# Cutting the next tile's RMSNorm into pieces between a tile's matmuls, in a four-layer diffusion backbone

## Chip, cores, metric

One Trainium2 chip, all 8 cores. Each core works on two context sequences and one latent sequence of its own with all the weights; the cores don't talk to each other. The metric is the device time of the slowest core, in microseconds.

## What is computed

A trunk of four layers over 2560 tokens per core (2 x 256 context, 2048 latent) with 1024 channels. Each layer has a mixer sub-layer and an MLP sub-layer. Both begin with an RMSNorm and a shift and scale, which is the part that this change moves:

```python
def rms_norm(x, g):
    xf = x.astype(jnp.float32)
    y = xf * lax.rsqrt(jnp.mean(xf * xf, axis=-1, keepdims=True) + EPS)
    return (y * g.astype(jnp.float32)).astype(x.dtype)

def modulate(h, shift, scale):
    return h * (1.0 + scale) + shift

def sq_relu_mlp(h, w1, w2):
    return jnp.square(jax.nn.relu(h @ w1)) @ w2

# odd layers, mixer: three projections of the normed tokens
a, gate, z = _split(h @ w_in, CONV_IN_SIZES)
u = a * jax.nn.sigmoid(gate)
```

Even layers mix tokens by attention, odd layers by a 31-tap convolution on u and a multi-scale pooling of z. All is returned in float32; matmul operands are bf16.

## The kernel before

The residual x stays in SBUF, channels on partitions: 8 blocks k of 128 channels, 5 tiles t of 512 tokens. There are no tiles of a framework: `op(engine, fn, reads, writes)` emits one instruction group and the semaphore waits that its resources need. Each engine runs its instructions in the order in which they were emitted, and that order is the order of the Python calls. Waits on its own earlier results are emitted too, except on TensorE. PSUM has 8 banks of 128x512 float32; `balloc` takes the first of a free list and `bfree` puts a bank back at its end, as soon as its last reader has been emitted.

**A norm** (`norm_tile`, from L468; 8 x 128 channels of one tile). For each k ScalarE squares x into one of two buffers sq (L473) and TensorE adds it up over the partitions with a matmul against a constant matrix (L475), all eight into one bank. ScalarE turns the bank into rstd by Ln (L478) and Exp with factor -0.5 (L481). Then, for each k, VectorE multiplies x by rstd into one of two buffers tmp (L484) and ScalarE applies scale and shift and writes the bf16 operand h (L486). The buffers tmp are also those of the MLP's ReLU and of the convolution layer's sigmoid.

**The MLP** (`mlp`, L497). The hidden width, 4096, is cut into 8 groups g of 512. The normed tokens of all 5 tiles are kept in `hbuf`. `h1stage` computes for one (g, t) four column blocks c: 8 matmuls into a bank (L519), ReLU on ScalarE into tmp (L524), square on VectorE into one of two h1 buffers (L527). `outstage` computes for one (g, t) eight output groups j of 4 matmuls (L546), each with a residual add on VectorE into x (L493). The norms are made during g = 0: that of tile 0 ahead of all, that of tile t + 1 at the end of `h1stage` of tile t. The order of calls is

```python
            h1stage(0)
            for k in range(len(seq)):
                if k + 1 < len(seq):
                    h1stage(k + 1)
                outstage(k)
```

so that the output block of tile t - 1 follows the norm of tile t + 1. I write h1(t) for `h1stage` of g = 0 and tile t.

**The convolution layer's projections** (`conv_layer`). For each tile and each of four column blocks c: 8 matmuls for a and 8 for the gate (L1223), sigmoid of the gate on ScalarE into tmp (L1228), product on VectorE (L1232), 8 matmuls for z (L1241), evacuated by ScalarE (L1248). The norm of tile t + 1 is emitted whole ahead of tile t's projections, into the other of two operand buffers. The taps of the convolution follow after tile 4. Attention layers have a norm of their own, at L756 to L772, which the change doesn't touch.

Of the kernel before, what the change touches and what calls it, by code (L numbers as in the profile page):

```python
# [15 lines left out]
NT = 5  # L16
TS = 512
# [225 lines left out]
def build_program():  # L243
# [26 lines left out]
    with es:  # L270
# [58 lines left out]
        def balloc():  # L329
            if pool_sel[0] == "side":  # L330
                assert side_free, "out of side PSUM banks"
                return side_free.pop(0)
            assert bank_free, "out of PSUM banks"
            return bank_free.pop(0)

        def bfree(b):
            if b in SIDE_POOL and pool_sel[0] == "side":
                side_free.append(b)
            else:
                bank_free.append(b)  # L340
# [123 lines left out]
        def dv(l, which, k, g):  # L464
            c = dcol(l, which, k, g)
            return der[:, c:c + 1]

        def norm_tile(l, half, t, dest, DEST):  # L468
# [13 lines left out]
            for k in range(8):  # L482
# [4 lines left out]
                                                           bias=dv(l, half * 3 + 1, k, grp), scale=dv(l, half * 3 + 0, k, grp)),  # L487
                   reads=(TMP[ti], DER), writes=(DEST,))

        def resid_add(l, half, j, t, b):  # L490
            grp = 0 if t == 0 else 1
            xs = x[:, j, t * TS:(t + 1) * TS]
            op("dve", lambda e: e.scalar_tensor_tensor(out=xs, in0=banks[b][:, :], scalar=dv(l, half * 3 + 2, j, grp),  # L493
                                                       in1=xs, op0=ALU.mult, op1=ALU.add),
               reads=(BANK[b], DER, X[j][t]), writes=(X[j][t],))

        def mlp(l, next_adaln):  # L497
# [9 lines left out]
            def h1stage(k):  # L507
                g, t = seq[k]
                hi = k % 2
                if t == 0:  # L510
                    w1s[g] = ring_get(("w1", l, g))
                w1, W1, s1 = w1s[g]
                for c in range(4):
                    b_ = balloc()

                    def pe(e, c=c, b_=b_):
# [11 lines left out]
                                                                    op=ALU.mult), reads=(TMP[ti],), writes=(H1[hi],))  # L528
                if t == NT - 1:
                    ring_done(s1)  # L530
                if g == 0 and t + 1 < NT:
                    norm_tile(l, 1, t + 1, hbuf[:, :, (t + 1) * TS:(t + 2) * TS], H[t + 1])

            def outstage(k):
                g, t = seq[k]
# [651 lines left out]
        def conv_layer(l):  # L1187
# [24 lines left out]
            norm_tile(l, 0, 0, hts[0], HTs[0])  # L1212
            for t in range(NT):
                ht, HT = hts[t % 2], HTs[t % 2]
                if t + 1 < NT:
                    norm_tile(l, 0, t + 1, hts[(t + 1) % 2], HTs[(t + 1) % 2])
                for c in range(4):
                    ba = balloc(); bg = balloc()
                    for (bk, wt, WR) in ((ba, ga, GA), (bg, gg, GG)):
                        def pe(e, bk=bk, wt=wt, c=c, ht=ht):  # L1220
# [24 lines left out]
                    for (s_, t0_, n) in segs_of_tile(t):  # L1245
# [2 lines left out]
                        op("act", lambda e, bz=bz, c=c, p0=p0, c0=c0, n=n: e.activation(out=zpad[:, c, p0:p0 + n], in_=banks[bz][:, c0:c0 + n], func=AF.Identity),  # L1248
                           reads=(BANK[bz],), writes=(Z[c],))
                    bfree(bz)  # L1250
            rst["limit"] = rst["got"] + 2
            for s_ in (sa, sg, sz):
                ring_done(s_)
# [395 lines left out]
```

How the kernel before makes its waits and increments, by code:

```python
    def _wait(self, eng, ev):  # L73
        if ev is None:
            return
        sem, val, src = ev
        if src == "pe" and eng.name == "pe":
            return
        k = id(sem)
        if eng.seen.get(k, 0) >= val:
            return
        eng.seen[k] = val
        eng.h.wait_ge(sem, val)
# [19 lines left out]
    def op(self, ename, fn, reads=(), writes=()):  # L103
        eng = self.E[ename]
        if eng.count >= SEM_LIMIT:
            eng.new_sem()
        self._deps(eng, reads, writes)
        ins = fn(eng.h)
        eng.count += 1
        ins.then_inc(eng.sem, 1)
        ev = (eng.sem, eng.count, ename)
        self._record(ev, reads, writes)
        return ev
# [1 line left out]
    def dma(self, qname, dsem, out, in_, reads=(), writes=()):  # L115
        q = self.Q[qname]
        self._deps(q, reads, writes)
        if dsem.last is not None:
            self._wait(q, dsem.last)
        if dsem.count + 16 > SEM_LIMIT:
            dsem.sem = self.alloc_sem("dma")
            dsem.count = 0
        ins = q.h.dma_start(out=out, in_=in_)
        dsem.count += 16
        ins.then_inc(dsem.sem, 16)
        ev = (dsem.sem, dsem.count, "dma")
        dsem.last = ev
        self._record(ev, reads, writes)
        return ev
```

## Time and profile before

| | us |
|---|---|
| timed runs, median (2 runs, 6399.52 to 6425.94) | 6412.73 |
| the profiled execution, its own time | 6108.65 |
| its span on the slowest core (5) | 6107.6 |
| spans of all cores | 6087.9 to 6107.6 |
| busy: TensorE, VectorE, ScalarE | 4746.5, 2905.7, 2423.0 |

The profile is of one execution on the chip, read on its slowest core. Times in rows are in microseconds from the start of the span, unless marked ns. PE is the matmul part of TensorE, PEld its weight loads, DVE is VectorE, ACT ScalarE. In a timeline, consecutive like instructions are one row with their count; behind it, in brackets, how long the engine had been idle before and what released it. Ends of matmuls are modelled, and a row of them runs 0.16 into the next. PEclk is the share of full clock granted to TensorE.

### The profile page before, as it was taken

The page shows a single profiled execution, that of the slowest core. Times are in us where ns is not written, and L with a number is a line of the kernel's source. Part 1 is how long each engine was busy: PE and PEld are TensorE (multiplying, and loading weights), DVE is VectorE, ACT ScalarE, POOL GpSimd, SP SyncE. Part 2 cuts the span into 40 slices and gives each one's busy share as a digit, 9 for nine tenths or more (in the row PEclk, how much of TensorE's full clock was granted, in tenths as well). Part 3 has the DMA queues.
Part 4 walks back from the last instruction along what each step waited for, and adds up shares of the span by engine and source line. Part 5 has one row for each costly group of instructions (what it writes and reads, how often), then busy time and mean ns, then how long its engine had stood idle before and what let it go on. Part 6 is the DMA issues. An engine that isn't in the chain of part 4 may idle for free.

```text
span 6107.6 us, 73738 instructions; the slowest of 8 cores (6087.9 to 6107.6 us)
## 1 busy us (share of the span) xinstructions
PE 4746.5 (78%) x22302; PEld 2010.9 (33%) x22302; DVE 2905.7 (48%) x4329; ACT 2423.0 (40%) x4104; POOL 79.5 (1%) x154
## 2 busy tenths in 40 slices
PE   1456677769998887699964767777799987859998
PEld 0123232214443433244421322222344434324443
DVE  1332345436564454366634415444565635436666
ACT  1335767752113423411133385776411152243113
POOL 0000000000000000000000000000000000000000
PEclk9578888879998988799975998988899988879998
DMA  6211010002221000132321100001122200011111
GB/s 143 39 30 32 8 35 1 8 14 56 56 56 30 8 1 1 28 63 56 60 50 31 22 18 1 1 1 21 28 56 56 42 16 8 1 27 21 35 28 69
DMA packets 35548, 191.90 MB, mean 31 GB/s; under 512 B 3936, under 2 KB 6304, under 8 KB 14944
## 3 DMA queue, kind: packets, MB, share of 16 engines
q0 software_dynamic: 21600, 157.30, 13.9%
q1 hardware_dynamic: 13568, 29.89, 1.5%
q8 instruction: 195, 3.19, 0.2%
q14 instruction: 185, 1.52, 0.1%
HBM read 332.27 MB, written 12.19 MB: 56 GB/s over the span
## 4 chain that ended last, share of the span: by engine, by line
PE 67%; ACT 13%; DVE 8%; issue 6%; DMA 5%; another core or an unknown queue 2%; ACTq 0%; DVEq 0%; SPq 0%; POOLq 0%
PE bank L519 17%; PE bank L546 17%; PE bank L625 7%; PE bank L598 5%; PE bank L1302 4%; PE bank L735 4%; DMA ring<-wstream 4%; ACT pt L611 3%; PE bank L1389 3%; PE bank L1093 3%; PE bank L1223 2%; ACT arena L486 2%; ACT sq L473 1%; PE bank L475 1%
## 5 line engine op out<-in xcount | busy, mean ns | idle before, releaser
L493 DVE SCALAR_TENSOR_TENSOR x<-bank,der,x 128x512 f32<-128x512 f32 x1712 | 1231.4, 748 | 280.2 <-PE bank L1093 122.4
L519 PE MATMUL bank<-arena,ring 128*128 128x512 bf16 x5120 | 1153.7, 384 | 101.8 <-ACT arena L486 101.8
L546 PE MATMUL bank<-arena,ring 128*128 128x512 bf16 x5120 | 1149.0, 383 | 19.7 <-ACT ft L524 10.9
L611 ACT ACTIVATE pt<-bank,negc 128x512 bf16<-128x512 f32 (+3 forms) x1760 | 962.3, 644 | 381.7 <-PE bank L598 258.3
L524 ACT ACTIVATE ft<-bank 128x512 f32<-128x512 f32 x640 | 382.1, 597 | 1792.4 <-PE bank L519 1709.6
L527 DVE TENSOR_TENSOR arena<-ft 128x512 bf16<-128x512 f32 x640 | 443.1, 692 | 779.3 <-ACT ft L524 776.0
L625 PE MATMUL bank<-pt,arena 128*128 128x512 bf16 (+3 forms) x1760 | 642.6, 367 | 208.4 <-ACT pt L611 204.2
L598 PE MATMUL bank<-arena 128*128 128x512 bf16 (+3 forms) x1760 | 654.7, 376 | 168.5 <-ACT arena L1106 89.7
L519 PEld LDWEIGHTS bank<-arena,ring 128*128 128x128 bf16 x5120 | 503.9, 99 | 724.0 <-issue 142.2
L546 PEld LDWEIGHTS bank<-arena,ring 128*128 128x128 bf16 x5120 | 503.7, 99 | 641.2 <-issue 54.2
L645 DVE TENSOR_TENSOR arena<-bank,ft 64x512 bf16<-64x512 f32 (+1 forms) x192 | 115.2, 600 | 779.4 <-ACT ft L644 764.7
L625 PEld LDWEIGHTS bank<-pt,arena 128*128 128x128 bf16 x1760 | 175.1, 99 | 714.7 <-issue 679.6
L735 PE MATMUL bank<-arena,ring 128*128 128x512 bf16 x1104 | 271.2, 405 | 122.8 <-ACT arena L772 122.8
L484 DVE TENSOR_TENSOR ft<-x,rstd 128x512 f32<-128x512 f32 x240 | 163.3, 691 | 314.9 <-ACT rstd L481 269.7
L1302 PE MATMUL bank<-arena,ring 128*128 128x512 bf16 (+1 forms) x1488 | 281.8, 351 | 40.1 <-DVE ring L1281 37.3
L598 PEld LDWEIGHTS bank<-arena 128*128 128x128 bf16 x1760 | 177.1, 101 | 247.3 <-issue 211.7
L475 PE MATMUL bank<-sq,onesm 128*128 128x512 bf16 x240 | 114.7, 492 | 168.7 <-ACT sq L473 142.6
L1093 PE MATMUL bank<-arena,ring 128*128 128x512 bf16 x640 | 217.1, 421 | 35.7 <-DVE ft L1069 15.4
L1389 PE MATMUL bank<-arena,ring 128*128 128x512 bf16 x640 | 165.4, 427 | 101.1 <-ACT arena L1376 101.1
L1281 DVE TENSOR_TENSOR ring<-ident_sb,params_sb 128x3968 bf16<-128x3968 bf16 x48 | 204.1, 4288 | 69.6 <-PE bank L1302 69.6
L486 ACT ACTIVATE arena<-ft,der 128x512 bf16<-128x512 f32 x240 | 195.2, 813 | 47.3 <-DVE ft L484 27.5
L473 ACT ACTIVATE sq<-x 128x512 bf16<-128x512 f32 x240 | 138.4, 621 | 190.3 <-DMA ring<-wstream 171.8
(150 smaller groups left out, 3111.3 us busy)
## 6 DMA issues: line engine op xcount, KB each, us to landing
ring<-wstream POOLq DMA_DIRECT2D x150, 1024.0 KB, 9.1
x<-xT SPq DMA_DIRECT2D x8, 1280.0 KB, 47.0
yT<-ft SPq DMA_DIRECT2D x40, 256.0 KB, 2.1
rope_t<-ropeA SPq DMA_DIRECT2D x8, 512.0 KB, 4.1
ropeB_all<-ropeB SPq DMA_DIRECT2D x8, 128.0 KB, 2.9
ockvT<-ft SPq DMA_DIRECT2D x2, 256.0 KB, 7.3
okT<-ft SPq DMA_DIRECT2D x2, 256.0 KB, 11.9
ov<-ft SPq DMA_DIRECT2D x2, 256.0 KB, 18.0
```

What stands on the lines that cost most here:

```text
L493: op("dve", lambda e: e.scalar_tensor_tensor(out=xs, in0=banks[b][:, :], scalar=dv(l, half * 3 + 2, j, grp), in1=xs, op0=ALU.mult, op1=ALU ...
L519: ins = e.matmul(banks[b_][:, :], lhsT=w1[:, kc * 512 + c * 128:kc * 512 + c * 128 + 128], rhs=hbuf[:, kc, t * TS:(t + 1) * TS], start=(kc ...
L524: op("act", lambda e, b_=b_, ti=ti: e.activation(out=tmp[ti][:, :], in_=banks[b_][:, :], func=AF.Relu), reads=(BANK[b_],), writes=(TMP[ti],))
L527: op("dve", lambda e, c=c, ti=ti: e.tensor_tensor(out=h1[hi][:, c, :], in0=tmp[ti][:, :], in1=tmp[ti][:, :], op=ALU.mult), reads=(TMP[ti], ...
L546: ins = e.matmul(banks[b_][:, :], lhsT=w2[:, c * 1024 + j * 128:c * 1024 + j * 128 + 128], rhs=h1[hi][:, c, :], start=(c == 0), stop=(c == 3))
L598: ins = e.matmul(banks[sbk][:, 0:n], lhsT=g["k"], rhs=g["q"], start=True, stop=(g["mask"] is None), skip_group_check=True)
L611: op("act", lambda e, sbk=sbk, n=n, pi=pi: e.activation(out=pt[pi][:, 0:n], in_=banks[sbk][:, 0:n], func=AF.Exp, bias=negc[:, 0:1], scale= ...
L625: op("pe", lambda e, g=g, pi=pi, n=n, c0=c0, f=(gi == 0), la=last, ob=ob: e.matmul(banks[ob][:, c0:c0 + n], lhsT=g["v"], rhs=pt[pi][:, 0:n ...
L735: ins = e.matmul(banks[bk][0:ncol, :], lhsT=wt[:, kc * 512 + col0:kc * 512 + col0 + ncol], rhs=ht[:, kc, :], start=(kc == 0), stop=(kc == 7))
L1093: ins = e.matmul(banks[b0][:, :], lhsT=wt[:, kc * 512 + jj * 128:kc * 512 + jj * 128 + 128], rhs=srcs[i](tok), start=(i == 0), stop=(i == ...
L1302: ins = e.matmul(banks[cb[c]][:, 0:n], lhsT=dg[:, tap * 128:(tap + 1) * 128], rhs=upad[:, c, p0 + tap - 15:p0 + tap - 15 + n], start=(tap ...
L1389: ins = e.matmul(banks[b0][:, :], lhsT=wt[:, kc * 512 + jj * 128:kc * 512 + jj * 128 + 128], rhs=hc[:, kc, :], start=(kc == 0), stop=(kc = ...
```

## The change

A generator, `norm_gen`, emits the same instructions as `norm_tile`, and stops after every second square and sum, after Exp, and after every fourth apply. In `h1stage` with g = 0, and in the projections of the convolution layer, two steps of it are taken ahead of each column block c. So squares and sums 0 to 3 stand ahead of c = 0, 4 to 7 ahead of c = 1, Ln, Exp and the applies 0 to 3 ahead of c = 2, the applies 4 to 7 ahead of c = 3. The norm's bank is given back ahead of c = 2. The norm of tile 0 is emitted as before. A second new function, `drive`, isn't called.

```diff
--- before.py
+++ after.py
@@ -487,6 +487,42 @@
                                                            bias=dv(l, half * 3 + 1, k, grp), scale=dv(l, half * 3 + 0, k, grp)),
                    reads=(TMP[ti], DER), writes=(DEST,))
 
+        def norm_gen(l, half, t, dest, DEST):
+            grp = 0 if t == 0 else 1
+            tokx = slice(t * TS, (t + 1) * TS)
+            b = balloc()
+            for k in range(8):
+                op("act", lambda e, k=k: e.activation(out=sq[k % 2][:, :], in_=x[:, k, tokx], func=AF.Square),
+                   reads=(X[k][t],), writes=(SQ[k % 2],))
+                op("pe", lambda e, k=k: e.matmul(banks[b][:, :], lhsT=onesm[:, :], rhs=sq[k % 2][:, :], start=(k == 0),
+                                                 stop=(k == 7), skip_group_check=True),
+                   reads=(SQ[k % 2], CONST), writes=(BANK[b],))
+                if k % 2 == 1:
+                    yield
+            op("act", lambda e: e.activation(out=rstd[:, :], in_=banks[b][:, :], func=AF.Ln, bias=epst[:, 0:1], scale=1.0),
+               reads=(BANK[b], CONST), writes=(RSTD,))
+            bfree(b)
+            op("act", lambda e: e.activation(out=rstd[:, :], in_=rstd[:, :], func=AF.Exp, scale=-0.5), reads=(RSTD,), writes=(RSTD,))
+            yield
+            for k in range(8):
+                ti = k % 2
+                op("dve", lambda e, k=k, ti=ti: e.tensor_tensor(out=tmp[ti][:, :], in0=x[:, k, tokx], in1=rstd[:, :], op=ALU.mult),
+                   reads=(X[k][t], RSTD), writes=(TMP[ti],))
+                op("act", lambda e, k=k, ti=ti: e.activation(out=dest[:, k, :], in_=tmp[ti][:, :], func=AF.Identity,
+                                                           bias=dv(l, half * 3 + 1, k, grp), scale=dv(l, half * 3 + 0, k, grp)),
+                   reads=(TMP[ti], DER), writes=(DEST,))
+                if k % 4 == 3:
+                    yield
+
...
         def resid_add(l, half, j, t, b):
             grp = 0 if t == 0 else 1
             xs = x[:, j, t * TS:(t + 1) * TS]
@@ -510,7 +546,13 @@
                 if t == 0:
                     w1s[g] = ring_get(("w1", l, g))
                 w1, W1, s1 = w1s[g]
+                ng = None
+                if g == 0 and t + 1 < NT:
+                    ng = norm_gen(l, 1, t + 1, hbuf[:, :, (t + 1) * TS:(t + 2) * TS], H[t + 1])
                 for c in range(4):
+                    if ng is not None:
+                        for _ in range(2):
+                            next(ng, None)
                     b_ = balloc()
 
                     def pe(e, c=c, b_=b_):
@@ -528,8 +570,9 @@
                                                                     op=ALU.mult), reads=(TMP[ti],), writes=(H1[hi],))
                 if t == NT - 1:
                     ring_done(s1)
-                if g == 0 and t + 1 < NT:
-                    norm_tile(l, 1, t + 1, hbuf[:, :, (t + 1) * TS:(t + 2) * TS], H[t + 1])
+                if ng is not None:
+                    for _ in ng:
+                        pass
 
             def outstage(k):
                 g, t = seq[k]
@@ -1212,9 +1255,11 @@
             norm_tile(l, 0, 0, hts[0], HTs[0])
             for t in range(NT):
                 ht, HT = hts[t % 2], HTs[t % 2]
-                if t + 1 < NT:
-                    norm_tile(l, 0, t + 1, hts[(t + 1) % 2], HTs[(t + 1) % 2])
+                ng = norm_gen(l, 0, t + 1, hts[(t + 1) % 2], HTs[(t + 1) % 2]) if t + 1 < NT else None
                 for c in range(4):
+                    if ng is not None:
+                        for _ in range(2):
+                            next(ng, None)
                     ba = balloc(); bg = balloc()
                     for (bk, wt, WR) in ((ba, ga, GA), (bg, gg, GG)):
                         def pe(e, bk=bk, wt=wt, c=c, ht=ht):
@@ -1248,6 +1293,9 @@
                         op("act", lambda e, bz=bz, c=c, p0=p0, c0=c0, n=n: e.activation(out=zpad[:, c, p0:p0 + n], in_=banks[bz][:, c0:c0 + n], func=AF.Identity),
                            reads=(BANK[bz],), writes=(Z[c],))
                     bfree(bz)
+                if ng is not None:
+                    for _ in ng:
+                        pass
             rst["limit"] = rst["got"] + 2
             for s_ in (sa, sg, sz):
                 ring_done(s_)
```

ScalarE's queue in the MLP of layer 0, around h1(1). Before (L524 is ReLU; L473, L478, L481, L486 the norm of tile 2):

```order
L524 ACTIVATE ft<-bank 128x512 x4
L473 ACTIVATE sq<-x 128x512 x8
L478 ACTIVATE rstd<-bank,epst 128x512
L481 ACTIVATE rstd<-rstd 128x512
L486 ACTIVATE arena<-ft,der 128x512 x8
```

And with the change (L566 is ReLU; L495, L502, L505, L511 the norm of tile 2):

```order
L495 ACTIVATE sq<-x 128x512 x4
L566 ACTIVATE ft<-bank 128x512
L495 ACTIVATE sq<-x 128x512 x4
L566 ACTIVATE ft<-bank 128x512
L502 ACTIVATE rstd<-bank,epst 128x512
L505 ACTIVATE rstd<-rstd 128x512
L511 ACTIVATE arena<-ft,der 128x512 x4
L566 ACTIVATE ft<-bank 128x512
L511 ACTIVATE arena<-ft,der 128x512 x4
L566 ACTIVATE ft<-bank 128x512
L495 ACTIVATE sq<-x 128x512 x4
```

The squares were eight in a row behind the four ReLUs. Now a ReLU stands between the two halves of them, and the ReLUs of c = 2 and c = 3 stand behind four applies each.

TensorE's queue there, h1(0), the norm of tile 1, h1(1), the norm of tile 2, the output block of tile 0 and h1(2), before:

```order
L519 MATMUL bank<-arena,ring 128x512 x32
L475 MATMUL bank<-sq,onesm 128x512 x8
L519 MATMUL bank<-arena,ring 128x512 x32
L475 MATMUL bank<-sq,onesm 128x512 x8
L546 MATMUL bank<-arena,ring 128x512 x32
L519 MATMUL bank<-arena,ring 128x512 x32
```

And with the change, from h1(0) to the first four sums and eight matmuls of h1(2) (L497 is the sum, L561 h1, L589 the output block):

```order
L561 MATMUL bank<-arena,ring 128x512 x8
L497 MATMUL bank<-sq,onesm 128x512 x4
L561 MATMUL bank<-arena,ring 128x512 x24
L497 MATMUL bank<-sq,onesm 128x512 x4
L561 MATMUL bank<-arena,ring 128x512 x8
L497 MATMUL bank<-sq,onesm 128x512 x4
L561 MATMUL bank<-arena,ring 128x512 x24
L589 MATMUL bank<-arena,ring 128x512 x32
L497 MATMUL bank<-sq,onesm 128x512 x4
L561 MATMUL bank<-arena,ring 128x512 x8
```

The four sums that stood with the others behind h1(1) now stand ahead of it, and the next four behind its first eight matmuls; the output block follows h1 directly.

ScalarE's queue in convolution layer 1, the norm of tile 2 and the projections of tile 1 to c = 1, before (L1228 sigmoid, L1248 evacuation of z):

```order
L473 ACTIVATE sq<-x 128x512 x8
L478 ACTIVATE rstd<-bank,epst 128x512
L481 ACTIVATE rstd<-rstd 128x512
L486 ACTIVATE arena<-ft,der 128x512 x8
L1228 ACTIVATE ft<-bank 128x512
L1248 ACTIVATE arena<-bank 128x512
L1228 ACTIVATE ft<-bank 128x512
L1248 ACTIVATE arena<-bank 128x512
```

And with the change, from squares 4 to 7, behind c = 0, to the end of tile 1 (L1273 sigmoid, L1293 evacuation of z):

```order
L495 ACTIVATE sq<-x 128x512 x4
L1273 ACTIVATE ft<-bank 128x512
L1293 ACTIVATE arena<-bank 128x512
L502 ACTIVATE rstd<-bank,epst 128x512
L505 ACTIVATE rstd<-rstd 128x512
L511 ACTIVATE arena<-ft,der 128x512 x4
L1273 ACTIVATE ft<-bank 128x512
L1293 ACTIVATE arena<-bank 128x512
L511 ACTIVATE arena<-ft,der 128x512 x4
L1273 ACTIVATE ft<-bank 128x512
L1293 ACTIVATE arena<-bank 128x512
```

The norm stood whole ahead of the four blocks. Now its Ln, Exp and applies stand behind the evacuations of c = 0 and 1 and ahead of those of c = 2 and 3.

## Rows read from the trace of the kernel before

**Rows 1.** Page of the profile, the chain that ended last, by engine
```profile
PE 67%; ACT 13%; DVE 8%; issue 6%; DMA 5%; another core or an unknown queue 2%; ACTq 0%; DVEq 0%; SPq 0%; POOLq 0%
```

**Rows 2.** The norm's sum matmuls, L475: count, ns min/median/max; idle time before
```profile
L475 PE MATMUL bank<-sq,onesm x240: 376/582/586, 1284.1 to 5543.6; 128*128 128x512 bf16 x120
...
  ACT sq L473: 142.6, 119
```

**Rows 3.** Timeline of TensorE, MLP of layer 0: start us, us, instructions [idle<-releaser]
```profile
1299.30 9.33 PE L519 MATMUL bank<-arena,ring 128*128 128x512 bf16 x32 [9.70 <-ACT arena L486]
...
1324.64 8.61 PE L519 MATMUL bank<-arena,ring 128*128 128x512 bf16 x32 [9.70 <-ACT arena L486]
1334.71 0.90 PE L475 MATMUL bank<-sq,onesm 128*128 128x512 bf16 x2 [1.47 <-ACT sq L473]
...
1339.19 7.07 PE L546 MATMUL bank<-arena,ring 128*128 128x512 bf16 x32
1349.16 9.99 PE L519 MATMUL bank<-arena,ring 128*128 128x512 bf16 x32 [2.90 <-ACT arena L486]
1360.72 0.79 PE L475 MATMUL bank<-sq,onesm 128*128 128x512 bf16 x2 [1.57 <-ACT sq L473]
...
1375.79 7.07 PE L519 MATMUL bank<-arena,ring 128*128 128x512 bf16 x32 [1.47 <-ACT arena L486]
...
1399.49 7.07 PE L519 MATMUL bank<-arena,ring 128*128 128x512 bf16 x32 [1.37 <-ACT arena L486]
```

**Rows 4.** Timelines of ScalarE and VectorE in the same MLP
```profile
1328.17 0.60 ACT L524 ACTIVATE ft<-bank 128x512 f32<-128x512 f32 x1 [3.67 <-PE bank L519]
1328.87 0.69 DVE L527 TENSOR_TENSOR arena<-ft 128x512 bf16<-128x512 f32 x1 [5.39 <-ACT ft L524]
...
1333.46 0.60 ACT L524 ACTIVATE ft<-bank 128x512 f32<-128x512 f32 x1 [1.13 <-PE bank L519]
1333.95 4.88 ACT L473 ACTIVATE sq<-x 128x512 bf16<-128x512 f32 x8
...
1339.45 0.69 ACT L478 ACTIVATE rstd<-bank,epst 128x512 f32<-128x512 f32 x1 [0.62 <-PE bank L475]
...
1341.75 7.16 ACT L486 ACTIVATE arena<-ft,der 128x512 bf16<-128x512 f32 x8 [0.89 <-DVE ft L484]
...
1361.19 1.15 ACT L473 ACTIVATE sq<-x 128x512 bf16<-128x512 f32 x2 [0.20 <-PE bank L475]
...
1374.44 5.35 DVE L493 SCALAR_TENSOR_TENSOR x<-bank,der,x 128x512 f32<-128x512 f32 x8
```

**Rows 5.** Timeline of TensorE, projections of the convolution layer 1
```profile
1948.35 1.11 PE L475 MATMUL bank<-sq,onesm 128*128 128x512 bf16 x2 [10.22 <-ACT sq L473]
...
1953.61 4.73 PE L1223 MATMUL bank<-arena,ring 128*128 128x512 bf16 x16
...
1992.97 3.62 PE L1223 MATMUL bank<-arena,ring 128*128 128x512 bf16 x16
...
2001.61 1.89 PE L1241 MATMUL bank<-arena,ring 128*128 128x512 bf16 x8
2004.85 0.89 PE L475 MATMUL bank<-sq,onesm 128*128 128x512 bf16 x2 [1.36 <-ACT sq L473]
...
2009.69 5.69 PE L1223 MATMUL bank<-arena,ring 128*128 128x512 bf16 x16
...
2079.62 1.89 PE L1241 MATMUL bank<-arena,ring 128*128 128x512 bf16 x8
```

**Rows 6.** Timeline of ScalarE in the same stretch
```profile
1985.94 7.16 ACT L486 ACTIVATE arena<-ft,der 128x512 bf16<-128x512 f32 x8 [0.89 <-DVE ft L484]
1993.12 1.28 ACT L1228 ACT_TABLE_LOAD   x1
1994.42 0.60 ACT L1228 ACTIVATE ft<-bank 128x512 f32<-128x512 f32 x1
```

**Rows 7.** One window: us, PE, PEld, DVE, ACT, POOL busy; PEclk; DMA; GB/s
```profile
1282.00:1300.00 18.00, 5.11 (x10) 1.12 (x11) 5.44 (x8) 12.41 (x18) 0.00 (x0) 0.50 0.01 1
```

More of the change, by code:

```diff
@@ L488, in norm_tile, with drive @@
                    reads=(TMP[ti], DER), writes=(DEST,))
+        def norm_gen(l, half, t, dest, DEST):
[24 more added lines that the diff above has]
+                    yield
+        def drive(gens):
+            gens = [g_ for g_ in gens if g_ is not None]
+            while gens:
+                for g_ in list(gens):
+                    try:
+                        next(g_)
+                    except StopIteration:
+                        gens.remove(g_)
         def resid_add(l, half, j, t, b):
```

## The prediction

> **What bounds the kernel now.** First the chain that ended last: TensorE carries 67% of it and ScalarE 13% [rows 1]. So a microsecond counts where TensorE stands still, or where ScalarE holds it up. Second, the line of the norm's sum matmuls, 240 of them for 30 norms: TensorE stood 142.6 us ahead of them for the squares of ScalarE [rows 2]. The same rows show both clock levels, 582 ns for such a matmul at 1.2 GHz and 376 ns at 2.4 GHz. Third, the timelines around one MLP and one convolution layer, because the sum says nothing of what the rest of a norm does.
>
> In the MLP [rows 3] a first-layer block h1(t) is 32 matmuls, 7.07 us at 2.4 GHz (pitch 0.216, so 1.73 for one column block c of eight). At 1334.71 the sum matmuls begin, 1.47 after h1(1) ended; the next block follows at 1339.19. From there the output block (7.07) runs, and h1(2) starts at 1349.16 after 2.90 of waiting for ScalarE's last scale-and-shift. The path is thus ScalarE's: squares, Ln, Exp and eight applies. Output blocks lie beside it. From 1299.30 to the end of h1(4) (1399.49 + 7.07, less 0.16 of modelled tail) it is 107.1 us.
>
> In the convolution layer [rows 5] the norm of the next tile is ahead of the tile's own 96 projection matmuls. TensorE pays the squares, from 2003.50 to 2009.69, that is 6.2 us. The Ln, Exp and applies cost nothing: PSUM's eight banks let TensorE run on beside them, and by the fourth column block ScalarE has caught up. I take this layer for both, and the MLP of layer 0 for all four. I count from 1947.6 (first sum matmul 1948.35, less 0.76) to the end of tile 4 at 2079.62 + 1.89 = 2081.5: 133.9 us. Forty matmuls take 8.64 (2001.61 less 1992.97), so one column block of 24 takes 5.18 and a tile 20.7. At 2.4 GHz throughout the stretch would be 6.0 + 5 x 20.7 + 3 x 6.2 = 128.1; the other 5.8 are matmuls at 1.2 GHz after a pause, as the 16 that took 4.73 and 5.69 instead of 3.46.
>
> **What the change moves.** It adds and removes no arithmetic. It cuts 24 norms (4 in each of four MLPs and two convolution layers) into four pieces: squares and sums 0 to 3 ahead of block c = 0, 4 to 7 ahead of c = 1, Ln, Exp and applies 0 to 3 ahead of c = 2, applies 4 to 7 ahead of c = 3. The queues are in order, and that turns against it twice. First, a sum matmul stands directly behind its square, so TensorE waits for it as before; and squares 4 to 7 now stand behind c = 0's evacuation in ScalarE's queue, which waits for c = 0's last matmul. They can't be started early. Second, the evacuations of c = 2 and c = 3 now stand behind four and eight applies.
>
> Prices from rows. A square is 0.61 apart (8 in 4.88), its matmul starts 0.76 later, an evacuation starts 0.2 after its matmuls and the next instruction 0.49 after that; from Ln to the first apply 2.30; eight applies 7.16, 0.9 each; a residual add 0.67 (8 in 5.35); a square that waits for its buffer starts 0.47 after the matmul that frees it (1360.72 to 1361.19) [rows 3, 4]. So the second piece, from c = 0's end to c = 1's start, is 0.2 + 0.49 + 0.76 + 3 x 0.62 + 0.25 = 3.6.
>
> **MLP, one layer.** Let T be the end of c = 1. TensorE does c = 2 and 3 until 3.5, then the output block. ScalarE: evacuation 0.2, Ln 0.7, applies from 3.0, evacuation of c = 2 at 6.6, VectorE's square 7.3 and multiply 8.0, applies from 8.8 to 12.3, evacuation of c = 3 at 12.4. Banks rotate by eight, and the eighth output group takes the bank of c = 3: it waits from 9.5 until 13.2, a new wait of 3.7. The next norm's bank is that of the first output group, whose residual add stands behind the square of c = 3 and ends at 14.5. Then sum 0 at 14.5, sum 3 at 16.4, c = 0 until 18.4, the second piece 3.6, c = 1 until 23.7: the step is 23.7. Between h1(0) and h1(1) there is no output block, and it is 22.8. From the start: 10.0 to the first T, 22.8, 2 x 23.65, and 14.5 + 6.9 = 21.4 for h1(4), 101.5 in all at 2.4 GHz. The layer before had 6.7 us of slow matmuls in its h1 blocks, as 9.33 and 9.99 for 7.07. Now there are eight short groups behind sparse stretches. Bounds: none slow, 101.5, which is 5.6 less than before; all eight and h1(4)'s start slow, 8 x 1.73 + 2.9 = 16.7, so 118.2 and 11.1 more. I take 10, between them: the groups of output and c = 2 have 3.7 of slack to be slow in, c = 0 and c = 1 none. 111.5 less 107.1 is +4.4, over four layers +18.
>
> **Convolution, one layer.** T again at the end of c = 1. The evacuation of z 0.1, table load 0.6, Ln 1.9, applies 4.2 to 7.8, table load 1.30 (1993.12 to 1994.42), sigmoid of c = 2 at 9.1 [rows 6], VectorE's product 9.8 and multiply 10.5, applies 11.25 to 14.8, sigmoid of c = 3 at 14.9, z 15.4, and only now square 0 of the next norm, 15.9. TensorE was through with c = 3 at 10.4. It stands until the sum matmul at 16.65; c = 0 starts at 18.8, ends 24.0, c = 1 runs from 27.5 to 32.7. Before, a tile was 20.7 + 6.2 = 26.9. First T at 17.4; tile 4 must wait for its norm until 14.9 (it waited for nothing before), then 20.7. Sum: 17.4 + 3 x 32.7 + 35.6 = 151.1 at 2.4 GHz against 128.1. Slow matmuls: nine pauses instead of four; I take 12 instead of 5.8. 163.1 less 133.9 is +29, twice +58. Bounds: none slow, +17 a layer; 2.9 at each of nine pauses (the dearest row, 9.99 for 7.07), 26, so +43.
>
> Those table loads are now on the path, two in each T-to-T stretch. The row has 1.28 each, and the sigmoid starts 1.30 after the load, right behind it; ahead of it the applies ended at 1993.1 [rows 4, 6]. The Trainium skill (ScalarE: Activation LUTs, "What ACT_TABLE_LOAD costs") adds a drain of some 1.38 us to every switch, about 2.66 together. By the page an estimate of eight stretches with two switches would add 22 us to the loss; the trace shows no such gap, so the sum has 1.30.
>
> **The sum.** +18 and +58 are +76 us on an execution of 6108.65 (span 6107.6). Nothing else moves: VectorE's instructions are the same and its added waits are in the steps above, no DMA, weight slot or GpSimd row changes place. The timed median, 6412.73, lies 304 above the profiled execution, more than any term here. The waits are ScalarE's and don't grow with that, so I add the same microseconds: 6489.
>
> **Rivals.**
> - The pieces hide as meant, faster. ScalarE idles beside the projection matmuls, two square buffers let two squares run ahead, and TensorE's rows show 142.6 us of waits to win. If every one of the 24 norm phases of 6.2 us vanished, it would be 149 less: 6264. It decides where ScalarE reaches a piece before TensorE does. Against it: squares 4 to 7 stand behind an evacuation that waits for TensorE. Only the first two squares of a tile can be early, and only if ScalarE isn't behind with applies.
> - Shorter pauses keep the clock up. Longest pause of the MLP 9.7 before, some 4 now; if no matmul is slow, the low bounds hold: 4 x -5.6 + 2 x 17 = +12, 6425. For it: h1(3) took 7.07 after a wait of 1.47 [rows 3]. Against: 9.99 after one of only 2.90, behind a sparse norm.
> - The clock falls at every piece: +44 and +86, +130, 6543. For it: the 18 us of sparse work at the start of the MLP were granted 0.50 throughout [rows 7], which is the 1.2 GHz level. Against: every block of rows 3 is back at pitch 0.216 before its end, since 9.99 for 32 is 13 or 14 slow ones.
> The Trainium skill (TensorE: Matmul & The Clock Gate, "Loop structure matters more than you think") says that a loop whose matmuls pause for waits runs cold; it stands with the last rival, and rows 3 agree in direction.
>
> **Chances.** Backlog as summed 0.62; clock stays up 0.20; clock falls everywhere 0.14; hidden as meant 0.04. The likeliest gives 6489. The range, 6425 to 6545, runs from the one clock case to the other. Two per cent, about what a measurement of this kernel can tell from no change, is 128 us: slower by more needs the last clock case and a little, 0.10; faster by more needs the hiding almost whole, 0.03; within, 0.87.
>
> **What would show it.** Right: in the convolution layer a wait of some 6 us ahead of the first sum matmul of tiles 1 to 3 and of 2 ahead of sum 4; tile 4's first matmul waiting for an apply; a tile period near 33 to 35. In the MLP a wait of 3 to 4 us ahead of the eighth output group, released by ScalarE's evacuation. The stretches 163 and 112 long. Wrong: sum matmuls 4 to 7 without a wait, or projection stretches of 128 or less. If waits are as described and the total isn't, the clock term is what failed.

## The result, and the profile after

The change makes the kernel slower by 1.5%: the ratio to the kernel before is 1.0154, 95% interval 1.0139 to 1.0169. The median of the timed runs is 6215.74 us, that of the kernel before, in runs taken beside these, 6398.66. In some executions the cores of a die ran at a lower clock, whatever the kernel, and both medians mix such executions with others, so ratios and counted times, here and below, are of the others alone: 6206.58 to 6215.74 against 6107.55 to 6126.38. The profiled execution has a span of 6203.3 on its slowest core, against 6107.6. The slowest core isn't the same one, so I also give the median span of each die: 6188.6 and 6189.8, against 6101.5 and 6102.5, that is +87.

From the page of the changed kernel, the chain that ended last and two groups of TensorE, which are busy us, mean ns | idle us before them and who ended most of it:

```profile
PE 64%; ACT 14%; DVE 8%; issue 6%; DMA 5%; another core or an unknown queue 2%; ACTq 0%; DVEq 0%; SPq 0%; POOLq 0%
...
L589 PE MATMUL bank<-arena,ring 128*128 128x512 bf16 x5120 | 1142.7, 381 | 65.8 <-ACT ft L566 53.9
L561 PE MATMUL bank<-arena,ring 128*128 128x512 bf16 x5120 | 1167.9, 387 | 0.4 <-DVE x L529 0.4
```

TensorE's share of the chain is 64% where it was 67% [rows 1], and ScalarE's 14% where it was 13%. The output blocks (L589) now wait 53.9 us for the ReLU, L566; before, 10.9. The h1 blocks (L561) wait for next to nothing, since a norm's sums now stand ahead of them; before, they waited 101.8 us for the applies. The sums of the pieces, by their line:

```profile
L497 PE MATMUL bank<-sq,onesm x192: 376/583/634, 1306.4 to 5630.3; 128*128 128x512 bf16 x192
...
  ACT sq L495: 196.5, 88
```

The 192 sums of the pieces alone wait 196.5 us for their squares; before, all 240 sums waited 142.6 [rows 2]. Part of that only moved over from the h1 blocks, so the three lines must be added up. With the 61.2 of the 48 sums that are emitted as before, and the 9.7 that the projections now wait for applies, the waits of TensorE around these norms are 321.7 us, against 255.3 (142.6, 101.8 and 10.9). What the pieces were to hide has grown by 66 us. The median duration of the sums is that of the 1.2 GHz level, 583 ns, as before (582).

TensorE in the MLP of layer 0 (L497 sums, L561 h1, L589 output), to set beside [rows 3]:

```profile
1306.37 1.10 PE L497 MATMUL bank<-sq,onesm 128*128 128x512 bf16 x2 [10.22 <-ACT sq L495]
...
1347.24 6.21 PE L589 MATMUL bank<-arena,ring 128*128 128x512 bf16 x28
1357.01 1.55 PE L589 MATMUL bank<-arena,ring 128*128 128x512 bf16 x4 [3.56 <-ACT ft L566]
1358.47 1.01 PE L497 MATMUL bank<-sq,onesm 128*128 128x512 bf16 x2
...
1360.81 1.89 PE L561 MATMUL bank<-arena,ring 128*128 128x512 bf16 x8
1364.06 0.89 PE L497 MATMUL bank<-sq,onesm 128*128 128x512 bf16 x2 [1.36 <-ACT sq L495]
...
1414.42 7.07 PE L589 MATMUL bank<-arena,ring 128*128 128x512 bf16 x32
```

The first 28 matmuls of tile 0's output block run on until 1353.3. Then TensorE stands 3.56 us ahead of the eighth output group, until 1357.01, released by the ReLU. The next sums start at 1358.47 and pause for squares at 0 to 3 and again at 4 to 7, with only eight matmuls between. From 1305.6 (sum 0 less 0.76) to 1414.42 it is 108.8 us, against 107.1. ScalarE in the same place shows who is late:

```profile
1350.33 0.57 ACT L566 ACTIVATE ft<-bank 128x512 f32<-128x512 f32 x1
1352.64 3.53 ACT L511 ACTIVATE arena<-ft,der 128x512 bf16<-128x512 f32 x4 [1.74 <-DVE ft L509]
1356.27 0.60 ACT L566 ACTIVATE ft<-bank 128x512 f32<-128x512 f32 x1
1356.76 1.14 ACT L495 ACTIVATE sq<-x 128x512 bf16<-128x512 f32 x2
```

The ReLU of c = 2 (1350.33) and that of c = 3 (1356.27) each follow on four applies (L511), and the next squares (L495) on the second ReLU. The four applies at 1352.64 waited 1.74 for VectorE, which squares c = 2 first.

TensorE in the projections of convolution layer 1 (L1268 a and gate, L1286 z), to set beside [rows 5]:

```profile
1956.76 1.10 PE L497 MATMUL bank<-sq,onesm 128*128 128x512 bf16 x2 [10.22 <-ACT sq L495]
...
2021.69 1.89 PE L1286 MATMUL bank<-arena,ring 128*128 128x512 bf16 x8
2030.14 1.10 PE L497 MATMUL bank<-sq,onesm 128*128 128x512 bf16 x2 [6.57 <-ACT sq L495]
...
2032.50 5.66 PE L1268 MATMUL bank<-arena,ring 128*128 128x512 bf16 x16
...
2041.24 0.89 PE L497 MATMUL bank<-sq,onesm 128*128 128x512 bf16 x2 [1.35 <-ACT sq L495]
...
2099.39 6.32 PE L1268 MATMUL bank<-arena,ring 128*128 128x512 bf16 x16 [4.87 <-ACT arena L511]
...
2121.08 1.89 PE L1286 MATMUL bank<-arena,ring 128*128 128x512 bf16 x8
```

The projections of tile 1 end at 2021.69 + 1.89 = 2023.58. TensorE stands 6.57 us until the first sum, where it stood 1.36 before. Sum 4 waits 1.35 behind c = 0, a wait that didn't exist. Tile 4 starts 4.87 late, released by an apply; before it started without a wait. The stretch from 1956.0 to 2121.08 + 1.89 = 2123.0 is 167.0 us, against 133.9. ScalarE in that stretch, to set beside [rows 6]:

```profile
2021.14 1.28 ACT L1273 ACT_TABLE_LOAD   x1
2022.44 0.60 ACT L1273 ACTIVATE ft<-bank 128x512 f32<-128x512 f32 x1
...
2024.77 3.53 ACT L511 ACTIVATE arena<-ft,der 128x512 bf16<-128x512 f32 x4 [1.25 <-DVE ft L509]
2028.40 0.60 ACT L1273 ACTIVATE ft<-bank 128x512 f32<-128x512 f32 x1
2028.89 0.59 ACT L1293 ACTIVATE arena<-bank 128x512 bf16<-128x512 f32 x1
2029.37 1.15 ACT L495 ACTIVATE sq<-x 128x512 bf16<-128x512 f32 x2
```

Behind the applies comes a table load, the sigmoid of c = 2, the evacuation of z, four more applies, the sigmoid and z of c = 3, and only at 2029.37 the first square of the next norm. That is 5.8 us after TensorE was through with the tile.

I cut both executions at the same places, 'norm of tile 0 ready' and 'last block of the stretch done', and took the length of each piece:

| stretch | before | after | difference |
|---|---|---|---|
| MLP, layers 0 to 3 | 107.1, 107.5, 105.2, 103.7 | 108.8, 110.9, 113.9, 108.6 | +18.7 |
| projections, layers 1 and 3 | 133.9, 134.2 | 167.0, 167.4 | +66.3 |
| all the rest, which the change leaves alone | 5416.0 | 5426.7 | +10.7 |

The rest differs by 6.3 us in what lies ahead of the first MLP norm and by 3.4 in the long stretch of layer 2's attention. The two executions are shown on two different cores, 5 and 4. Cut in the same way on all eight cores of both, the medians are 419.6 and 442.4 for the four MLP stretches, 268.9 and 333.5 for the two of the projections, and 5413.1 and 5413.8 for the rest. So the rest is unchanged (in the kernel before alone it is 5402.9 to 5420.0, by core), and the loss is +22.8 in the MLPs and +64.6 in the projections, together the +87 of the dies. The MLP's share looks smaller on the cores of the table because core 5 of the kernel before has two of its longest: in layer 0 it is 107.2 there, and six of the eight cores have 103.2 to 105.6. By layer the medians grow by 5.5, 4.8, 8.4 and 5.0.

### The profile page after: what moved, and what is told of

The parts are those of the page before. It is cut to its first block, busy times and chain, and to the rows that moved or that the text cites. A ratio compares the mean times of both kernels' runs of the same rounds, so it can differ in the third digit from the quotient of the medians.

```text
span 6203.3 us, 73476 instructions; the slowest of 8 cores (6176.1 to 6203.3 us)
## 1 busy us (share of the span) xinstructions
PE 4772.0 (77%) x22302; PEld 2016.1 (33%) x22302; DVE 2904.5 (47%) x4329; ACT 2422.3 (39%) x4108; POOL 79.5 (1%) x154
## 4 chain that ended last, share of the span: by engine, by line
PE 64%; ACT 14%; DVE 8%; issue 6%; DMA 5%; another core or an unknown queue 2%; ACTq 0%; DVEq 0%; SPq 0%; POOLq 0%
PE bank L589 17%; PE bank L561 16%; PE bank L668 6%; PE bank L641 5%; PE bank L1350 4%; PE bank L778 4%; DMA ring<-wstream 4%; ACT pt L654 3%; PE bank L1437 3%; PE bank L1136 3%; ACT arena L511 2%; PE bank L1268 2%; ACT arena L815 1%; ACT sq L495 1%
## 5 line engine op out<-in xcount | busy, mean ns | idle before, releaser
L589 PE MATMUL bank<-arena,ring 128*128 128x512 bf16 x5120 | 1142.7, 381 | 65.8 <-ACT ft L566 53.9
L561 PE MATMUL bank<-arena,ring 128*128 128x512 bf16 x5120 | 1167.9, 387 | 0.4 <-DVE x L529 0.4
L566 ACT ACTIVATE ft<-bank 128x512 f32<-128x512 f32 x640 | 381.7, 596 | 1801.5 <-PE bank L561 1717.4
L589 PEld LDWEIGHTS bank<-arena,ring 128*128 128x128 bf16 x5120 | 500.1, 98 | 681.7 <-issue 88.5
L561 PEld LDWEIGHTS bank<-arena,ring 128*128 128x128 bf16 x5120 | 507.8, 99 | 622.9 <-issue 47.9
L497 PE MATMUL bank<-sq,onesm 128*128 128x512 bf16 x192 | 89.2, 487 | 204.9 <-ACT sq L495 196.5
L778 PEld LDWEIGHTS bank<-arena,ring 128*128 128x128 bf16 x1104 | 114.9, 105 | 277.6 <-issue 168.8
L1350 PEld LDWEIGHTS bank<-arena,ring 128*128 128x128 bf16 x1488 | 146.4, 99 | 172.7 <-issue 48.6
L1387 ACT ACTIVATE ft<-bank,der 128x512 f32<-128x512 f32 (+1 forms) x48 | 29.6, 616 | 426.9 <-PE bank L1379 395.7
```

Source lines behind the costliest of these rows:

```text
L561: ins = e.matmul(banks[b_][:, :], lhsT=w1[:, kc * 512 + c * 128:kc * 512 + c * 128 + 128], rhs=hbuf[:, kc, t * TS:(t + 1) * TS], start=(kc ...
L566: op("act", lambda e, b_=b_, ti=ti: e.activation(out=tmp[ti][:, :], in_=banks[b_][:, :], func=AF.Relu), reads=(BANK[b_],), writes=(TMP[ti],))
L589: ins = e.matmul(banks[b_][:, :], lhsT=w2[:, c * 1024 + j * 128:c * 1024 + j * 128 + 128], rhs=h1[hi][:, c, :], start=(c == 0), stop=(c == 3))
L778: ins = e.matmul(banks[bk][0:ncol, :], lhsT=wt[:, kc * 512 + col0:kc * 512 + col0 + ncol], rhs=ht[:, kc, :], start=(kc == 0), stop=(kc == 7))
L1350: ins = e.matmul(banks[cb[c]][:, 0:n], lhsT=dg[:, tap * 128:(tap + 1) * 128], rhs=upad[:, c, p0 + tap - 15:p0 + tap - 15 + n], start=(tap ...
```

## The experiments

Spans are the medians of the two dies of each kernel's profiled execution. The kernel before has 6101.5 and 6102.5. The two columns behind them are the sums of the four MLP stretches and of the two projection stretches in that execution, each the median of its eight cores (of cores 0 to 3 for early_sq); the last has the time of the counted runs, the profiled one among them, over all that were taken beside one of these kernels.

| kernel | die medians | against 6102 | MLPs | projections | counted runs |
|---|---|---|---|---|---|
| before | 6101.5, 6102.5 | 0 | 419.6 | 268.9 | 17 runs, 6107.3 to 6144.3 |
| the change | 6188.6, 6189.8 | +87 | 442.4 | 333.5 | 7 runs, 6204.3 to 6215.7 |
| conv_only | 6172.4, 6170.3 | +69 | 421.4 | 339.2 | 3 runs, 6191.7 to 6196.7 |
| mlp_only | 6125.8, 6124.4 | +23 | 444.8 | 268.0 | 6142.9, 6147.2 |
| conv_app_c1 | 6128.8, 6123.2 | +24 | 421.3 | 285.6 | 4 runs, 6136.3 to 6141.4 |
| conv_warm | 6148.2, 6152.3 | +48 | 419.1 | 315.7 | 3 runs, 6161.9 to 6175.7 |
| mlp_relu_first | 6098.3, 6114.1 | -4 to +12 | 429.8 | 267.8 | 4 runs, 6124.9 to 6128.5 |
| early_sq | 5993.9 (one die) | -108 | 360.1 | 228.3 | 6006.5 |
| early_sq_again | 6033.3, 6003.8 | -98 to -69 | 359.9 | 229.1 | 5 runs, 6013.1 to 6048.7 |

A ratio with an interval was measured for the change, mlp_relu_first and early_sq_again alone. For the others the columns of the stretches carry the reading. They are steadier than the spans: mlp_only's projections, which are those of the kernel before, differ from it by 0.9, and the MLPs of conv_only, conv_app_c1 and conv_warm by 1.8 at most.

**Each part alone.** conv_only undoes the MLP's part:

```diff
-                if g == 0 and t + 1 < NT:
-                    ng = norm_gen(l, 1, t + 1, hbuf[:, :, (t + 1) * TS:(t + 2) * TS], H[t + 1])
...
-                if ng is not None:
-                    for _ in ng:
-                        pass
+                if g == 0 and t + 1 < NT:
+                    norm_tile(l, 1, t + 1, hbuf[:, :, (t + 1) * TS:(t + 2) * TS], H[t + 1])
```

> Pieces in the convolution layers alone, the MLPs' norms whole as before. Computes everything. Backlog theory (evacuations and the next norm's squares stand behind four and eight applies): the two projection stretches keep what they have with the change, 33 us more each (167.0 and 167.4 against 133.9 and 134.2), so about +66 us, ratio 1.011. Rival, the MLPs carry it: under +25 us, ratio under 1.004.

mlp_only undoes the convolution layer's part:

```diff
-                ng = norm_gen(l, 0, t + 1, hts[(t + 1) % 2], HTs[(t + 1) % 2]) if t + 1 < NT else None
+                ng = None
+                if t + 1 < NT:
+                    norm_tile(l, 0, t + 1, hts[(t + 1) % 2], HTs[(t + 1) % 2])
```

> Pieces in the MLPs alone, the convolution layers' norms whole as before. Computes everything. My working: four stretches +1.7, +3.4, +8.7, +5.0, so about +19 us, ratio 1.003. Rival, both parts load each other (clock, slots of weights): the two ratios together with conv_only's fall short of or pass the change's 1.0154 by more than 0.003.

conv_only gave +69 (+66 expected) and mlp_only +23 (+19 expected). Together 92, the change 87: the parts add up, within what executions differ by. The convolution layers, with 8 of the 24 norms, carry three quarters of the loss. TensorE in conv_only's projections, sum 0 of tile 0's pieces, sum 0 of tile 2's and the last z:

```profile
1962.85 1.10 PE L497 MATMUL bank<-sq,onesm 128*128 128x512 bf16 x2 [10.22 <-ACT sq L495]
...
2036.32 1.10 PE L497 MATMUL bank<-sq,onesm 128*128 128x512 bf16 x2 [6.57 <-ACT sq L495]
...
2130.80 1.89 PE L1283 MATMUL bank<-arena,ring 128*128 128x512 bf16 x8
```

The wait of 6.57 us is there unchanged, so it doesn't come from the MLP's part. This core's stretch is 170.6 us (2130.80 + 1.89 less 1962.1), 3.6 more than the change's; 3.1 of that are slow matmuls behind the sums.

**Is it the split of the squares, or the applies?** conv_app_c1 is conv_only with Ln, Exp and all eight applies ahead of c = 1, where ScalarE can still catch up; the squares stay in two pieces:

```diff
                 for c in range(4):
                     if ng is not None:
-                        for _ in range(2):
+                        for _ in range((2, 9, 0, 0)[c]):
                             next(ng, None)
                     ba = balloc(); bg = balloc()
```

> As conv_only, but everything behind square 3 (squares 4 to 7, Ln, Exp, all eight applies) stands ahead of c = 1, so ScalarE has c = 1 to 3 to catch up. The squares are split as in the change. Backlog theory: the waits of 6 to 7 us ahead of the first sum of tiles 1 to 3 fall to 1.4, tile 4 starts without a wait; a stretch of 20.7 x 5 + 3.3 + 4 x 3.5 + 3 x 3.5 = 131 at 2.4 GHz, about 145 with slow matmuls: +22 us in two layers, ratio 1.004. Rival, the split of the squares and the clock are the cost and the backlog isn't: about conv_only's +66 us, ratio 1.011.

+24 instead of +69. TensorE in its projections:

```profile
1959.72 1.11 PE L497 MATMUL bank<-sq,onesm 128*128 128x512 bf16 x2 [10.25 <-ACT sq L495]
...
2021.31 0.89 PE L497 MATMUL bank<-sq,onesm 128*128 128x512 bf16 x2 [1.36 <-ACT sq L495]
...
2081.11 3.62 PE L1265 MATMUL bank<-arena,ring 128*128 128x512 bf16 x16
...
2100.10 1.89 PE L1283 MATMUL bank<-arena,ring 128*128 128x512 bf16 x8
```

After tile 1 the first sum waits 1.36 instead of 6.57, and tile 4 (2081.11) follows on tile 3 without a wait. The stretch is 2102.0 less 1959.0, 143.0 us (145 expected). So 24 of the 33 us by which a stretch of the change is longer come from where the applies stand. The waits themselves are 21 of them: ahead of the first sums of tiles 1 to 3 and of tile 4 TensorE stands 25.5 us in the change (7.51, 6.57, 6.56, 4.87) and 4.3 here (1.62, 1.36, 1.36, none). The other 9 are left for the second wait for squares in each tile and the clock.

**The clock.** conv_warm is conv_only with matmuls in the waits, whose result nothing reads:

```diff
+                if warm is not None:
+                    wb = balloc()
+                    for _ in range(24 if (k == 0 and t > 1) else (4 if k == 4 else 1)):
+                        op("pe", lambda e, wb=wb: e.matmul(banks[wb][:, :], lhsT=onesm[:, :], rhs=warm[0][:, 0:512], start=True,
+                                                    stop=True, skip_group_check=True),
+                           reads=(warm[1], CONST), writes=(BANK[wb],))
+                    bank_free.insert(0, wb)
                 op("pe", lambda e, k=k: e.matmul(banks[b][:, :], lhsT=onesm[:, :], rhs=sq[k % 2][:, :], start=(k == 0),
...
-                ng = norm_gen(l, 0, t + 1, hts[(t + 1) % 2], HTs[(t + 1) % 2]) if t + 1 < NT else None
+                ng = norm_gen(l, 0, t + 1, hts[(t + 1) % 2], HTs[(t + 1) % 2], warm=(gz, GZ)) if t + 1 < NT else None
```

> As conv_only, with matmuls added whose result isn't used, ahead of the sums: 24 of 512 columns ahead of sum 0 (tiles 1 to 3), 4 ahead of sum 4, one ahead of each other, to keep TensorE busy in its waits. It measures what the fallen clock costs. Clock theory: a stretch has 167 - 151 = 16 us of slow matmuls; they go to about 5, so 20 us less than conv_only in two layers, +45 us, ratio 1.0075. Rival, the waits are all of it and the slow matmuls are hidden anyway: as conv_only, +66 us; or the added matmuls stand on the path: slower than conv_only.

+48 against +69: keeping TensorE busy in its waits gives 21 us back, 20 were expected. In the timeline (L500 are the added matmuls, L504 sums, L1272 a and gate, L1290 z) six of the eight blocks behind the sums run at full pitch, as 15 in 3.40; the first of the stretch and one of tile 3 don't (15 in 4.59):

```profile
2023.50 5.34 PE L500 MATMUL bank<-ring,onesm 128*128 128x512 bf16 x24
2030.23 0.38 PE L504 MATMUL bank<-sq,onesm 128*128 128x512 bf16 x1 [1.39 <-ACT sq L495]
...
2032.42 3.40 PE L1272 MATMUL bank<-arena,ring 128*128 128x512 bf16 x15
...
2066.21 4.59 PE L1272 MATMUL bank<-arena,ring 128*128 128x512 bf16 x15
...
2118.32 1.89 PE L1290 MATMUL bank<-arena,ring 128*128 128x512 bf16 x8
```

The whole stretch as one window, of this kernel, of conv_only, of the change and of the kernel before (us; busy PE, PEld, DVE, ACT, POOL; granted clock; DMA; GB/s):

```profile
1960.70:2120.20 159.50, 144.11 (x612) 60.41 (x624) 35.96 (x57) 83.53 (x125) 0.53 (x1) 0.95 0.01 2
```

```profile
1962.10:2132.70 170.60, 134.21 (x512) 53.42 (x512) 35.96 (x57) 83.37 (x125) 0.53 (x1) 0.83 0.01 2
```

```profile
1956.00:2123.00 167.00, 131.16 (x512) 52.57 (x512) 35.99 (x57) 83.38 (x125) 0.53 (x1) 0.85 0.01 2
```

```profile
1947.60:2081.50 133.90, 123.62 (x512) 51.16 (x512) 36.22 (x57) 80.95 (x123) 0.53 (x1) 0.92 0.02 2
```

The granted clock is 0.95 against conv_only's 0.83, and the stretch 159.5 against 170.6, though it does 113 matmuls more (13 of all are missing from the trace). The medians of the cores say the same: 315.7 against 339.2 for the two stretches, 23.5 less. The wait from the end of tile 1 to the first sum is still 6.7 us (2023.50 to 2030.23), because ScalarE sets it.

**In the MLP: does the wait ahead of the eighth output group cost anything?** mlp_relu_first is mlp_only with applies 4 to 7 behind the ReLU of c = 3:

```diff
                     if ng is not None:
-                        for _ in range(2):
+                        for _ in range((2, 2, 2, 0)[c]):
                             next(ng, None)
                     b_ = balloc()
```

> As mlp_only, but applies 4 to 7 stand behind the ReLU of c = 3 instead of ahead of it. All arithmetic. Chain theory: the wait of 3.6 us ahead of the eighth output group goes, but the next squares and residual adds still stand behind the same applies, so the next sum 0 comes only some 0.7 us earlier a step: about 8 us less than mlp_only, +15 us, ratio 1.0025. Rival, that wait is lost time in itself: 12 waits of 3.6 us are 43 us, so -20 us, ratio 0.997.

The ratio is 1.0019 (1.0001 to 1.0036), 1.0025 expected and 0.997 by the rival. TensorE in its first MLP:

```profile
1343.63 7.07 PE L589 MATMUL bank<-arena,ring 128*128 128x512 bf16 x32
1354.13 1.01 PE L497 MATMUL bank<-sq,onesm 128*128 128x512 bf16 x2 [3.43 <-ACT sq L495]
...
1403.64 3.59 PE L561 MATMUL bank<-arena,ring 128*128 128x512 bf16 x10 [2.62 <-ACT arena L511]
```

The output block is whole, 32 matmuls without a wait, and TensorE stands 3.43 us ahead of the next sum 0 instead. The wait moved from one side of four matmuls to the other, and ahead of h1(4), behind the last norm, it is 2.62 (1403.64) instead of 3.56. On core 1 of both kernels, over all four layers, TensorE's waits for the ReLU ahead of the output groups fall from 54.3 to 10.6 us. Of these 44 us, 33 come back ahead of the sums and of h1 (for squares 141.9 instead of 117.5, for applies 10.7 instead of none, for residual adds 0.9 instead of 3.3), and 11 are gone. So most of the wait is set by ScalarE's chain through the eight applies to the next squares, wherever in the step it shows. The four MLP stretches are 15.0 us shorter than mlp_only's (429.8 against 444.8, medians of the cores), where the chain gave 8 and the rival 43. The rival fell, and the chain as summed explains about half; where the rest comes from no run shows.

**A version by the same reasons, the other way round.** If the waits come from a sum right behind its square, and from squares behind evacuations, then all squares must stand ahead of c = 0 and the sums far behind. That takes eight square buffers: in the MLP from the arena's unused end, in the convolution layers the two sq, three pt and three quarters of the rope table's space, all idle there.

```diff
+            for k in range(8):
+                op("act", lambda e, k=k: e.activation(out=sq8[k], in_=x[:, k, tokx], func=AF.Square),
+                   reads=(X[k][t],), writes=(SQ8[k],))
+            yield
             b = balloc()
             for k in range(8):
-                op("act", lambda e, k=k: e.activation(out=sq[k % 2][:, :], in_=x[:, k, tokx], func=AF.Square),
-                   reads=(X[k][t],), writes=(SQ[k % 2],))
-                op("pe", lambda e, k=k: e.matmul(banks[b][:, :], lhsT=onesm[:, :], rhs=sq[k % 2][:, :], start=(k == 0),
+                op("pe", lambda e, k=k: e.matmul(banks[b][:, :], lhsT=onesm[:, :], rhs=sq8[k], start=(k == 0),
...
-                if k % 2 == 1:
-                    yield
...
-                if k % 4 == 3:
-                    yield
...
# MLP, then convolution layer
-                        for _ in range(2):
+                        for _ in range((1, 0, 0, 1)[c]):
...
-                        for _ in range(2):
+                        for _ in range((1, 9, 0, 0)[c]):
```

> Both places, all arithmetic. Eight square buffers in place of two: all eight squares of the next norm stand ahead of c = 0 on ScalarE, the eight sums behind c = 0 (convolution) or ahead of c = 3 (MLP), with Ln and Exp behind them; the eight applies ahead of c = 1 (convolution) or behind c = 3 (MLP). Queue theory (what counts is that a sum stands far behind its square, and the applies ahead of blocks that let ScalarE catch up): the sums run without waits. Convolution tile 21.6 against 26.9, stretch about 114 against 134, so -40 us in two layers. MLP step 18.2 against 23.7, set by ScalarE's and VectorE's chain, stretch about 87 against 106, so -76 us in four. Together -116 us, ratio 0.981. Rival, interleaving as such costs (clock, banks): ratio 1.00 or above.

> The same kernel as early_sq, timed again, because only one of its runs could be compared. Queue theory: ratio 0.981 to 0.984 (undisturbed cores of early_sq: 5994 us span against 6100). If interleaving as such cost: 1.00 or above.

The ratio is 0.9822, 95% interval 0.9793 to 0.9851. This version beats the kernel before by 1.8% and the change by 3.3%. TensorE in the MLP of layer 0, on core 0 of early_sq (L561 h1, L499 sums, L589 output), and behind it ScalarE between two of its steps (L566 ReLU, L511 applies):

```profile
1298.44 7.64 PE L561 MATMUL bank<-arena,ring 128*128 128x512 bf16 x24 [9.70 <-ACT arena L486]
...
1339.84 7.03 PE L561 MATMUL bank<-arena,ring 128*128 128x512 bf16 x24 [2.82 <-ACT arena L511]
1346.70 1.89 PE L499 MATMUL bank<-arena,onesm 128*128 128x512 bf16 x8
...
1360.27 7.03 PE L561 MATMUL bank<-arena,ring 128*128 128x512 bf16 x24 [3.04 <-DVE x L527]
...
1389.06 7.07 PE L589 MATMUL bank<-arena,ring 128*128 128x512 bf16 x32
```

```profile
1350.47 0.60 ACT L566 ACTIVATE ft<-bank 128x512 f32<-128x512 f32 x1 [0.37 <-PE bank L561]
1352.63 5.35 ACT L511 ACTIVATE arena<-ft,der 128x512 bf16<-128x512 f32 x6 [1.56 <-DVE ft L509]
```

Eight sums in 1.89 without a pause, where before 4.5 us passed from the first sum to the output block [rows 3]. The step is 20.4 (1339.84 to 1360.27), the stretch 90.6 us (to 1389.06) against 107.1; 18.2 and 87 were expected. What is left is the chain of ScalarE and VectorE: the applies start at 1352.63, 2.2 us behind the start of the ReLU of c = 3, and TensorE stands 2.8 to 3.0 ahead of h1(2), h1(3) and h1(4). In the convolution layer's projections (L1271, L1289):

```profile
1933.81 5.67 PE L1271 MATMUL bank<-arena,ring 128*128 128x512 bf16 x16 [9.70 <-ACT arena L486]
...
1962.18 1.89 PE L1289 MATMUL bank<-arena,ring 128*128 128x512 bf16 x8
1963.90 0.59 PE L499 MATMUL bank<-sq,onesm 128*128 128x512 bf16 x2
...
1965.63 3.62 PE L1271 MATMUL bank<-arena,ring 128*128 128x512 bf16 x16
...
2046.41 1.89 PE L1289 MATMUL bank<-arena,ring 128*128 128x512 bf16 x8
```

The sums follow on z and the next block on the sums, without a wait. The stretch is 114.5 us, 114 expected, against 133.9; a tile is 22.9, 21.6 expected. Over all stretches the gain is 60 us in the MLPs, where 76 were expected, and 40 in the projections, as expected; early_sq_again has the same (359.9 and 229.1), and what one of its dies is longer by lies outside of the stretches. This version moves three things at once, the squares, the sums and the applies, and no run tells them apart.

## Why the prediction was right

It said +76 us on the profiled execution, ratio 1.0124; measured are +87 by the medians of the dies and 1.0154. Its sum was right in direction and place, and 11 us short in size. Its absolute time, 6489, is 76 on top of a median of two timed runs that lies 304 above the profiled execution, so it means no more than this ratio.

- **The convolution layer** (+58 predicted; measured +66 on the profiled cores, +64.6 by the medians). The step named the new wait ahead of sum 0 (6.25, measured 6.57), the backlog of eight applies and two table loads ahead of the next square, and tile 4's wait (4.5, measured 4.87, released by an apply, as said). conv_app_c1 showed that the place of Ln, Exp and the applies is the cause of 24 of the 33 us a stretch. The stretch was to be 163 and is 167.0. The slow matmuls of its projections add up to 12.2 us (from the first row of each block against 3.62), and 12 were taken. So the term that is short is the chain at 2.4 GHz, 151.1 where 154.8 come out. Most of it can be named: the first sums themselves ran at 1.2 GHz, 1.45 a pair instead of 1.25, and they stand on the path (0.8 in four tiles); in tile 0 the evacuations come in two forms, and the wait behind it is 7.51 (1.3 more than summed); the other three waits are 0.3 to 0.4 longer each. The text ahead of the numbers gave 2 us for the wait ahead of sum 4, and it is 1.35 to 1.66; the tile period was 37.3, 37.0 and 33.9 where 33 to 35 was said.
- **The MLP** (+18 predicted; +18.7 on the profiled cores, +22.8 by the medians). The wait ahead of the eighth output group was said to be 3.7, released by the ReLU; it is 3.56. The stretches are 108.8 to 113.9, against 111.5. That the sum agrees on the profiled cores is luck. It took layer 0 of one core, 107.1, as what all four layers have before; the medians are 103.7, 105.9, 105.4 and 103.6. And the 10 us of slow matmuls were a choice between bounds 16.7 apart. mlp_relu_first showed that the wait ahead of the eighth group is mostly not lost time in itself, since three quarters of it came back behind the block, and that the chain as summed explains about half of what moving four applies gave.
- **The table loads.** In the change the sigmoid of c = 2 starts 1.30 after its load (2021.14 to 2022.44), and the load directly behind the applies. The drain of 1.38 us more in the Trainium skill (ScalarE: Activation LUTs, "What ACT_TABLE_LOAD costs") shows in neither trace. The measured excess over the sum, 11 us, is half of the 22 us that it would have added, and the terms above account for most of that excess without it.
- **The rivals.** "The pieces hide as meant" fell: TensorE's waits around these norms grew by 66 us. "Shorter pauses keep the clock up" fell: the granted clock of the convolution stretch went from 0.92 to 0.85; and in the MLP the longest pauses didn't shrink to some 4, since two of 10.22 and 10.07 stayed ahead of the first and second norm's pieces, where no output block runs. "The clock falls at every piece" is right in direction, and conv_warm priced it: of conv_only's 69 us, some 21 are clock, and the rest is waits and what slow matmuls were left. The Trainium skill (TensorE: Matmul & The Clock Gate, "Loop structure matters more than you think") has it that a loop nest decides whether matmuls stay warm, and that one which waits between them runs cold. The granted clocks of conv_only and conv_warm, 0.83 and 0.95, agree.

Left open are where the other half of mlp_relu_first's gain comes from, and which of early_sq's three moves gives how much.

## What to carry to other kernels

Where each engine runs its queue in order, a producer and its consumer that are emitted side by side waited for each other here in every piece, whole or cut. The version that won had other work of the waiting engine between them, and as many buffers as that takes. Before inserting a block of a side engine's work among its evacuations, add up what then stands ahead of the last evacuation and of the next item that the main engine needs; the same work placed early in a tile is hidden, and late in it becomes the wait of the next. A wait that disappears from one line may only have moved; read the length of the step, not the wait. And read a small term on all cores: one core's layer was 4 us off the median of the eight, as much as the term.

## What the runs showed of the hardware

113 useless matmuls made a stretch of the projections 11 us shorter, 159.5 against conv_only's 170.6: the granted clock rose from 0.83 to 0.95, and that outweighed them, because they stood where TensorE waited anyway. And a short wait on the squares can cost twice. Most of the sums that pause for them ran at the 1.2 GHz level (583 ns median), and a pair of such sums took 1.45 us in the step where a pair at the 2.4 GHz level took 1.25; on the path that comes on top of the wait. A table load between ACTIVATEs cost 1.30 us from its start to the next ACTIVATE, with no gap ahead of it.
